# Wide products and a scalar-side convolution in the second feed-forward of a two-block transformer kernel

## The edit

Iterations 2 to 9 of the second feed-forward get the order with halves of G2 and U2 and with the down tiles spread. Their residual goes through ScalarE copies and accumulating DMA transfers, as in the first feed-forward. The convolution is done by halves of a column block: ScalarE multiplies u by all three taps out of one PSUM bank into SBUF, and VectorE only adds the shifted parts, over a half at a time. The half that was last transposed is finished in the following iteration.

```diff
+ORDER_WIDE2 = "P1 E1 G3 P5 E5 D0 U3 E46 P3 P6 D1 P7 E73 P2 D2 P4 D3".split()
...
-    return ORDER_FIRST2 if i == 1 else ORDER
+    return ORDER_FIRST2 if i == 1 else ORDER_WIDE2 if i < NF - 1 else ORDER
...
+        for i in range(2, NF - 1):
+            for n in range(Q):
+                group_read(pool, ("ffn2_down", i - 1, n))
+                k = n % 2
+                pool.dma_start(x[:, :, n * N:(n + 1) * N], staged[k][:], accum_op=ALU.add).then_inc(staged_added[k], 16)
...
-        def last_tap(i, half, dst):
-            act.wait_ge((ua_turned, ub_turned)[half], i + 1)
-            for j in range(C):
...
+        def last_tap(i, which, half):
+            act.wait_ge(ua_turned if which == "a" else ub_turned, 2 * i + half + 1)
...
+            for w in (2, 1, 0):
+                if w == 0 and before_it:
+                    act.wait_ge(tap0_added, before_it)
+                for j in (2 * half, 2 * half + 1):
...
+                    if w == 2:
+                        end = nc.scalar.activation(dst[:, j, :], src, ACT.Identity, bias=taps[:, 3, bass.ds(col, 1)],
+                                                   scale=taps[:, 2, bass.ds(col, 1)])
+                    else:
+                        to = tap1_of(which, half) if w == 1 else tap0
+                        end = copy(to[:, j % 2, :], src, taps[:, w, bass.ds(col, 1)])
+            end.then_inc(drained[bank], 1)
...
-                    end = nc.vector.scalar_tensor_tensor(out=dst[:, j, gone:], in0=src,
-                                                         scalar=taps[:, w, bass.ds(col, 1)], in1=dst[:, j, gone:],
-                                                         op0=ALU.mult, op1=ALU.add)
...
+        def taps_on(i, which, half):
+            dst = (conv_a if which == "a" else conv_b)[:, 2 * half:2 * half + 2, :]
+            bank_read(dve, (f"ffn2{which}", i, half), turn_bank(i, which, half))
+            before_it = halves_turned(i, which, half)
+            nc.vector.tensor_tensor(dst[:, :, 1:], dst[:, :, 1:], tap1_of(which, half)[:, :, 0:S - 1],
+                                    ALU.add).then_inc(tap1_added, 1)
+            dve.wait_ge(tap1_added, before_it + 1)
+            nc.vector.tensor_tensor(dst[:, :, 2:], dst[:, :, 2:], tap0[:, :, 0:S - 2], ALU.add).then_inc(tap0_added, 1)
...
+                if name == ("D2" if wide else "P2"):
+                    taps_on(i, "b", 0)
                 if name == "P4":
-                    taps_on(i, 1, conv_b)
...
+                    taps_on(i, "b", 1)
+                if name == ("D3" if wide else "D0"):
+                    taps_on(i, "a", 0)
+                if not wide and name == "D1":
+                    taps_on(i, "a", 1)
+                if not wide and name[0] == "D":
...
+                    add_group(t, ("ffn2_down", i - 1, n))
```

More of the change, by code:

```diff
@@ L203 @@
 Step = namedtuple("Step", "slot count")
-Sum = namedtuple("Sum", "count slot other other_count made name")
+Sum = namedtuple("Sum", "count slot other other_count made name after")
 def plan_weights():
@@ L240, in with_products @@
         where.update({f"D{n}": (down_weight, down_row, n * N) for n in range(Q)})
-        two_ahead = {11: ("P7", "P4"), len(ORDER_WIDE): ('E73', 'P7')}.get(len(order), ())
+        two_ahead = ("P7", "P4") if len(order) == len(ORDER_PAIR) else ()
+        if order is ORDER_WIDE:
+            two_ahead = ('E73', 'P7')
+        if order is ORDER_WIDE2:
+            two_ahead = ('P7', 'P5', 'E5')
         made = {name: at[name] - (2 if name in two_ahead else 1) for name in T_FORMS if name in at}
@@ L256, in with_products @@
                 mine, other = need(T_FORMS[name][0]), need(T_FORMS[name][1])
-                sums[at[name]] = Sum(0, mine.slot, other.slot, other.count, made[name], name)
+                after = at.get({"E5": "E1", "E46": "E5"}.get(name))
+                sums[at[name]] = Sum(0, mine.slot, other.slot, other.count, made[name], name, after)
                 steps.append(Step(mine.slot, None))
@@ L328, in ffn @@
             group((f"ffn{which}", i, "sums"), first)
-            if order_of(which, i) is ORDER_WIDE:
+            if "E1" in order_of(which, i):
                 for n in range(Q):
@@ L376, in plan_pairs, with turn_bank @@
     return pairs
+def turn_bank(i, which, half):
+    return 0 if i in (1, NF - 1) and (which, half) == ("a", 1) else 3
 def plan_misc_banks():
@@ L441, in plan_misc_banks @@
             piece(("sums2", i), (0, 1, 2))
-        piece(("ffn2a", i), (0, 1))
-        piece(("ffn2b", i), (2, 3))
+        for which in ("ab" if i == 0 else "ba"):
+            for half in range(2):
+                piece((f"ffn2{which}", i, half), (turn_bank(i, which, half),))
     return before
@@ L535, in build @@
     s2_lo = place("s2_lo", [P, 4, C, P], F32R, ph + 32 * KB)
+    tap0 = place("tap0", [P, 2, S], F32, ph + 56 * KB)
     h2_last_hi = place("h2_last_hi", [P, C, S], F32R, ph + 24 * KB)
@@ L637, in build @@
     ub_turned = sem("ub_turned")
-    tap2_done = [sem("tap2_a_done"), sem("tap2_b_done")]
-    tap1_done = [sem("tap1_a_done"), sem("tap1_b_done")]
+    tap1_added = sem("tap1_added")
+    conv_done = [sem("conv_a_done"), sem("conv_b_done")]
+    tap0_added = sem("tap0_added")
     silu_done = sem("silu_done")
@@ L705, in last_bank, with tap1_of, halves_turned @@
         return misc[:, n, :] if tok == 0 else acc[:, pair_of(("ffn2_down", NF - 1, n)), n // 2, :]
+    def tap1_of(which, half):
+        return (u_a if which == "a" else u_b)[:, :, half * S:(half + 1) * S]
+    def halves_turned(i, which, half):
+        if i == 0:
+            return 2 * (which == "b") + half
+        return 4 * i + 2 * (which == "a") + half
     def pair_results(stage):
@@ L773, in _ @@
         load(causal[:], ins["causal"], tables2_loaded)
+        for n in range(Q):
+            group_read(pool, ("ffn2_down", 0, n))
+        for i in range(2, NF - 1):
+            for n in range(Q):
+                group_read(pool, ("ffn2_down", i - 1, n))
+                k = n % 2
+                pool.dma_start(x[:, :, n * N:(n + 1) * N], staged[k][:], accum_op=ALU.add).then_inc(staged_added[k], 16)
         pool.wait_ge(tile_used, STEP[("ffn2", NF - 1), "P4"] + 1)
@@ L838, in turn, with turn_half @@
                         src[:, tok, j * P:(j + 1) * P], ident[:, :])
+            return end
+        def turn_half(src, half, bank):
+            for j in (2 * half, 2 * half + 1):
+                for tok in range(TOK):
+                    end = nc.tensor.transpose(misc[:, bank, j % 2 * S + tok * P:j % 2 * S + (tok + 1) * P],
+                                              src[:, tok, j * P:(j + 1) * P], ident[:, :])
             return end
@@ L1031, in pair_step @@
                     else:
-                        pe.wait_ge(wide_lo_done, 1)
+                        pe.wait_ge(wide_lo_done, 1 if t < FFN2_T else 2)
                         hi, lo = wide_hi[:, form], wide_lo[:, form]
@@ L1136, in hid_turn_half @@
             banks_free(("ffn1", i, half))
[L1137 to L1141, removed]
+            turn_half(hid, half, 3).then_inc(hid_turned, 1)
         def ht_ready(i):
@@ L1220, in _, with ua_turn @@
         merge_down(MERGE_T[Q], Q - 1, after=small_pieces, a=(mg_last_hi, mg_last_lo))
-        def ua_turn(i):
+        def ua_turn(i, half):
             if i == 0:
@@ L1227, in ua_turn, with ub_turn @@
                     bank_read(pe, ("sums2", i), b)
-            banks_free(("ffn2a", i))
-            turn(u_a, (0, 1)).then_inc(ua_turned, 1)
-        def ub_turn(i):
+            banks_free(("ffn2a", i, half))
+            turn_half(u_a, half, turn_bank(i, "a", half)).then_inc(ua_turned, 1)
+        def ub_turn(i, half):
             if i == 0:
@@ L1236, in ub_turn @@
                 group_read(pe, ("ffn2", i, "sums"))
-            banks_free(("ffn2b", i))
-            turn(u_b, (2, 3)).then_inc(ub_turned, 1)
+            banks_free(("ffn2b", i, half))
+            turn_half(u_b, half, turn_bank(i, "b", half)).then_inc(ub_turned, 1)
         def h2_is_ready(i):
@@ L1243, in ffn2_after, with ua_first @@
         def ffn2_after(i):
+            wide = "E1" in order_of(2, i)
             def after(k, name):
[L1245 to L1250, removed]
-            return after
+                if i == 1 and k < 2:
+                    ub_turn(0, k)
+                if i > 2 and k == 0:
+                    ua_turn(i - 1, 1)
+                if name == ("D2" if wide else "P2"):
+                    ub_turn(i, 0)
+                if name == "P4":
+                    ub_turn(i, 1)
+                if name == ("D3" if wide else "D0"):
+                    ua_turn(i, 0)
+                    if not wide:
+                        ua_turn(i, 1)
+            return after
+        def ua_first(t):
+            if t - FFN2_T in (4, 5):
+                ua_turn(0, t - FFN2_T - 4)
         project(FFN2_T, ("ffn2", 0, "a"), 3, after=small_pieces)
```

(140 more changed lines are left out.)

## The program it belongs to

```python
def causal_dwconv(u, w, b):
    S = u.shape[1]
    up = jnp.pad(u, ((0, 0), (CONV_WIDTH - 1, 0), (0, 0)))
    y = b
    for j in range(CONV_WIDTH):
        y = y + w[j] * up[:, j:j + S]
    return y
...
    h2 = rmsnorm_2(x, ffn_norm_w[l])
    up = causal_dwconv(h2 @ w_ffn_up[l], conv_w[l], conv_b[l])   # 2048 -> 2 * 5632
    a, b = jnp.split(up, 2, axis=-1)
    x = x + (jax.nn.silu(a) * b) @ w_ffn_down[l]                 # 5632 -> 2048
    return rmsnorm_2(x, final_norm_w)
```

## Where the time went without the edit

| what | value |
| --- | --- |
| time, median of 3 runs | 2513.29 us (2513.29 to 2514.61) |
| the profiled execution | 2511.66 us, span 2509.8 us |
| PE busy | 2487.6 us (99%), 11364 matmuls, granted clock 0.999 |
| PEld busy | 2059.3 us (82%) |
| DVE busy | 2049.7 us (82%) |
| ACT busy | 1425.5 us (57%) |
| POOL busy | 54.0 us (2%) |
| DMA | mean 200 GB/s |
| chain that ended last | PE 92%, DVE 4%, issue 2% |

### One profiled run, no edit

The page is one execution under the profiler, slowest core; times in us unless marked ns, Lnnn a source line. Parts: engine busy times, 40 slices in busy tenths (PEclk is TensorE's granted clock), DMA queues, the critical chain, the costliest instruction groups (busy, mean ns, idle before and its releaser), DMA issues.

```text
span 2509.8 us, 28228 instructions
## 1 busy us (share of the span) xinstructions
PE 2487.6 (99%) x11364; PEld 2059.3 (82%) x11364; DVE 2049.7 (82%) x1679; ACT 1425.5 (57%) x1335; POOL 54.0 (2%) x55
## 2 busy tenths in 40 slices
PE   8999999999999999999999999999999999999998
PEld 7887888888888888887888888888888888888887
DVE  6877667888898888869688657777789999999997
ACT  6554555566666666555555555444655555555554
POOL 0000000000000000010000000000000000000000
PEclk9999999999999999999999999999999999999999
DMA  8446346677777777765555656547565555555553
GB/s 282 164 158 212 129 162 201 209 236 239 237 236 235 238 238 238 226 207 171 181 173 183 215 167 218 176 160 251 175 215 197 200 190 198 196 191 192 192 189 114
DMA packets 251072, 501.47 MB, mean 200 GB/s; under 512 B 8336, under 2 KB 8464, under 8 KB 250688
## 3 DMA queue, kind: packets, MB, share of 16 engines
q1 hardware_dynamic: 238496, 473.05, 55.3%
q0 software_dynamic: 11872, 25.58, 5.2%
q10 hardware_dynamic: 576, 1.05, 0.1%
HBM read 476.57 MB, written 2.10 MB: 191 GB/s over the span
## 4 chain that ended last, share of the span: by engine, by line
PE 92%; DVE 4%; issue 2%; ACT 1%; DMA 1%; SPq 0%; DVEq 0%; ACTq 0%
PE acc L791 22%; PE acc L795 22%; PE acc L793 22%; PE misc L791 7%; PE misc L795 6%; PE misc L793 6%; PE misc L836 2%; DVE w_lo L1792 2%; DMA w_raw<-in_w_in 1%; ACT w_hi L1285 1%; PE acc L808 1%; PE acc L804 1%; PE acc L806 1%; DVE w_raw L1772 1%; PE misc L808 0%
## 5 line engine op out<-in xcount | busy, mean ns | idle before, releaser
L1792 DVE TENSOR_TENSOR w_lo<-w_raw,w_hi 128x2048 fp32r<-128x2048 f32 x453 | 1023.0, 2265 | 207.3 <-ACT w_hi L1285 205.5
L1285 ACT ACTIVATE w_hi<-w_raw 128x2048 fp32r<-128x2048 f32 x453 | 858.9, 1899 | 413.0 <-PE acc L795 284.7
L791 PE MATMUL acc<-w_hi,xt_hi 128*128 128x512 f32 x1204 | 477.3, 396 | 5.8 <-ACT qk_stage L1288 2.3
L795 PE MATMUL acc<-w_hi,xt_lo 128*128 128x512 f32 x1204 | 470.4, 391 | 0.0
L793 PE MATMUL acc<-w_lo,xt_hi 128*128 128x512 f32 x1204 | 469.8, 390 | 0.0
L791 PEld LDWEIGHTS acc<-w_hi,xt_hi 128*128 128x128 f32 x1204 | 226.7, 188 | 56.7 <-issue 3.0
L1792 DVE TENSOR_TENSOR w_lo<-w_raw_more,w_hi 128x2048 fp32r<-128x2048 f32 x98 | 224.0, 2286 | 57.1 <-ACT w_hi L1285 56.9
L795 PEld LDWEIGHTS acc<-w_hi,xt_lo 128*128 128x128 f32 x1204 | 226.4, 188 | 47.7
L793 PEld LDWEIGHTS acc<-w_lo,xt_hi 128*128 128x128 f32 x1204 | 226.9, 188 | 45.2
L1285 ACT ACTIVATE w_hi<-w_raw_more 128x2048 fp32r<-128x2048 f32 x98 | 187.9, 1917 | 87.6 <-PE acc L795 42.4
L791 PE MATMUL misc<-w_hi,xt_hi 128*128 128x512 f32 x568 | 223.6, 394 | 0.0
(11 more groups left out here) (363 smaller groups left out, 3727.4 us busy)
## 6 DMA issues: line engine op xcount, KB each, us to landing
w_raw<-in_w_in SPq DMA_DIRECT2D x136, 1024.0 KB, 5.1
w_raw<-in_w_ffn_up SPq DMA_DIRECT2D x60, 1024.0 KB, 5.0
w_raw<-in_w_gate SPq DMA_DIRECT2D x33, 1024.0 KB, 6.2
w_raw<-in_w_down SPq DMA_DIRECT2D x33, 1024.0 KB, 5.5
w_raw<-in_w_out SPq DMA_DIRECT2D x32, 1024.0 KB, 5.2
w_raw_more<-in_w_ffn_up SPq DMA_DIRECT2D x28, 1024.0 KB, 5.1
w_raw<-in_w_ffn_down SPq DMA_DIRECT2D x28, 1024.0 KB, 6.5
w_raw<-in_w_up SPq DMA_DIRECT2D x27, 1024.0 KB, 5.2
```

What stands on the lines that cost most here:

```text
L791: nc.tensor.matmul(bank, hi[:, j, :], w_hi[:, t % RING, j, :], start=first and j == 0, stop=False, skip_group_check=shared)
L795: end = nc.tensor.matmul(bank, lo[:, j, :], w_hi[:, t % RING, j, :], start=False, stop=last and j == C - 1, skip_group_check=shared)
L1285: nc.scalar.activation(w_hi[:, t % RING, rows], raw_tile(steps[t].slot)[:, rows], ACT.Copy).then_inc(hi_ready, 1)
L1792: nc.vector.tensor_tensor(w_lo[:, t % RING, rows], raw_tile(steps[t].slot)[:, rows], w_hi[:, t % RING, rows].bitcast(F32), ALU.subtract).t ...
```

## On the chip

Change in run time: +0.6%.

The kernel became slower: 2528.07 us median (2527.19 to 2530.5, 5 runs) against 2513.29 us (2512.62 to 2514.61, 5 runs), a ratio of 1.006 with a 95% interval of 1.0047 to 1.0072. The profiled spans are 2526.3 and 2509.8 us, 16.5 us apart.

The account below looks back on a forecast made before the run. The prediction took TensorE, busy for all 120.00 us of its window, to bound the second feed-forward. Fewer matmuls save 10.6 us at most, VectorE's waits give back 2.6, leaving 8 us: 2505 us, range 2499 to 2524.

Parts of the forecast that it names:

- TensorE's saving: Second feed-forward, iterations 2 to 9: G2 and U2 take 42 products instead of 48, saving 10.6 us at most.
- VectorE's load: Changed iterations of the second feed-forward: 59.7 us by operations, 62 us from the first feed-forward; 95 to 98% full.
- the term by which most of the saving arrives: Iterations 2 to 9: VectorE waits for three ScalarE taps in a row, some 0.3 us each iteration, leaving 8 us.
- to judge ScalarE by its free share: Second feed-forward: ScalarE takes sixteen more tap products and the residual's copies, with 52 us of 120 free.
- The way to the other side: Changed iterations: full VectorE can't make up four waits each, period some 65.5 us, kernel 2523 us; slower had chance 0.27.

## Looking back

### Why the prediction was wrong

The prediction was 2505 us with 2499 to 2524 as the range, and the kernel took 2528.07 us, slower than the 2513.29 us before. The main cause: sixteen tap products per iteration that the change gave to ScalarE stand in a chain that TensorE waits for in every wide iteration. With these products left out in iterations 2 to 9 the kernel took 2503.92 us, so they cost 24 us; with as many multiplications of the same size, from other data, put on ScalarE instead where nothing waits for them it took 2506.12 us. So it is their place and not their amount.

- Held: TensorE's saving, 6 matmuls in each of 8 iterations, put at 10.6 us at most. With the tap products left out, an iteration took 63.13 us where 63.0 us had been forecast, 1.44 us less than in the old order (64.57 us), and the kernel came out 10.0 us under the kernel before (2503.92 against 2513.95 us). That the total comes so near is luck in part: eight times 1.44 us is 11.5 us, and the last iteration still lost 2.3 us (49.52 against 47.24 us).
- Held: VectorE's load, forecast as 95 to 98% full. In the run without those products, in which VectorE adds as much and TensorE was busy all the time, it was busy for 115.72 of 120 us, 96%.
- Failed: the term by which most of the saving arrives and VectorE gives back "some 0.3 us per iteration, where it waits for three taps in a row of ScalarE". The taps were the right place to look, but the size was off by nearly ten times and the path was another. The taps cost 2.85 us per iteration (65.98 against 63.13 us), more than the 1.44 us that an iteration saved; and it was not VectorE's time that was lost, but TensorE's: it waited at D0 for the low part of the activations, which comes behind the taps, and at D3 for ScalarE's copy of the residual. The step behind it was to judge ScalarE by its free share, 52 of 120 us. That share says nothing of when ScalarE delivers. It waited up to 3.9 us for the transposes, and then others waited for it.
- What was overlooked was in the change itself: the new order moves D0 from the twelfth step to the sixth and the transposes of column a from behind D0 to behind D3 and the next P1. Before, the last iteration's activations were ready 23 us ahead of D0; after, D0 waited for them 1.2 us. The first feed-forward, from which the prediction took VectorE's load under "this order", has D0 as early as the fifth step, but without the taps in front of it. Leaving out the tap products of column a alone took D0's wait away and brought 2510.79 us. The rest hangs on column b: the copy of the residual that D3 needs stands behind b's taps in ScalarE's order.
- The way to the other side that the prediction named, 2523 us, had VectorE set the period, too full to make up its waits for the taps. It came out on the right side and near in number, but not by its reason, so that was luck: relieving VectorE of 7.9 of 110 us by leaving out most of two weight sums left the time at 2528.06 us. VectorE's fullness cost nothing. Its order of work is another matter: three weight splits, 5.8 us, stand between the last add of the convolution and the low part of the activations, which started 2.1 us after its last input was ready. No run moved them, so what part of D0's wait that order would take away is not shown.
- A part that nobody priced was the last iteration, which keeps the old order: 52.79 us against 47.24 us before, 5.5 us of the 16.5 us between the two profiles. TensorE waited 2.94 us for a weight there, and the granted clock fell to 0.60 right behind the wait. Without the tap products in the iterations ahead, its longest wait was 0.92 us. Of the 5.5 us, another order of that iteration's tiles gave back about 2 us by the trace, and its time, 2526.37 us, can't be told from 2528.07 us. Another 1.4 us of the profiles' difference arose ahead of the wide iterations and lies within the scatter of profiles.

The Trainium skill, on its page "Perfetto Trace Analysis", section "Optimizing Scalar/DVE Operations", says that ScalarE or VectorE can cause bubbles on other engines without being saturated, and that smaller pieces may then finish sooner. The traces agree with the first part: ScalarE was busy for 88.16 of 120 us while TensorE waited for it. No run here shows the second: the convolution goes by halves in every run of the changed kernel.

An experiment that put P3 ahead of D0 was meant to buy slack without less work and failed for a reason of its own: it took 2568.06 us. By the plan U3's weight tile came to share a slot with the tile used right ahead of it, and ScalarE waited 8.85 us for the load. A version that has all the work and the slack was not found; ScalarE's copy of the residual ahead of the taps, and the low part of the activations ahead of VectorE's splits, are two that were not tried.

### What to carry to other kernels

Free time on ScalarE was worth nothing here where its answer was awaited. Before work is moved to an engine with free time, follow the result from its first input to its first consumer, and count the steps of the bottleneck engine between them before and after. An order that brings a consumer forward (here D0, from the twelfth to the sixth step) can spend slack that no share of busy time shows. And a reorder changes which loads share a buffer, so look at the plan of slots before reading such a run as a test of slack.

### What was not expected of the hardware

With the tap products left out, VectorE at 96% of a stretch (115.72 of 120 us) did not slow TensorE at all, which was busy for 120.00 us: here being nearly full was no bottleneck.

A single idle time of 2.94 us on TensorE was followed by a granted clock of 0.60 over the next 4 us and matmuls 0.43 us apart, while the waits of 1.2 us in seven iterations left it at 1.00. The Trainium skill's page "TensorE: Matmul & The Clock Gate", section "HAM oscillation — how this bites in real kernels", describes that waits of TensorE are paid a second time by a lower clock behind them; this trace agrees for the long wait, with 9.86 us for 36 products that took 8.16 us in the kernel before. The length of the wait alone does not settle it: with P3 put ahead of D0, a wait of 3.48 us was followed by a granted clock of 0.62 over 4 us, and one of 3.66 us in the next iteration by 1.00.

A tap product of 128x256 from PSUM advanced ScalarE by 0.365 us (0.73 us for two in the chain), though the group's mean duration is 522 ns: neighbours overlap. The Trainium skill's page "VectorE: DVE Perf Modes", section "The TRN2 errata — SBUF-src ops pay a fixed extra latency per instruction", gives 172 cycles plus one per element at 1.2 GHz for ScalarE from PSUM to SBUF, an estimate of 0.357 us for 256 elements, which agrees with the chain's figure.
